# Context products of the routed experts in pieces of four chunks, and the transposes moved beside those pieces

## The edit

In block 0 the four context pieces of a matrix become one piece of 64 matmuls of the same shape as before, behind the four latent pieces of that matrix. A semaphore of its own (used_ctx, raised by 4) tells that it is done and frees the raw places; the latent pieces now free the w_hi/w_lo places (used, by 1). The turns stand ahead of or behind a context piece, and the reads of ScalarE and VectorE are moved to match. In block 1 the two turns of tokens stand in one pair behind the up products and the two of hidden rows in one pair behind the down products, each on its two banks. The number of matmuls, transposes, loads and conversions stays the same.

```diff
@@ -889,7 +890,7 @@
             yield LAST, range(EXP_CHUNKS)
 
 
-        freed = used if context else lo_done
+        freed = used_ctx if context else lo_done
         def bank(g):
             return turned[:, 0 if context else g, :].rearrange("p (k m) -> p k m", k=4)
 
@@ -1004,72 +1005,71 @@
                             for m, (a, w) in enumerate(((tokens_hi, hi), (tokens_hi, lo), (tokens_lo, hi))):
                                 last = nc.tensor.matmul(sums[:, n, :], a[:, k, :], w[:, cols], start=k == 0 and m == 0,
                                                         stop=k == KC - 1 and m == 2)
-                    if not context:
-                        last.then_inc(used, 1)
-
-                def products_ctx(e, t, tokens, c):
-
-                    w = ring.raw[static(e, t) % ring.PLACES]
-                    for kk in range(2):
-                        k = 2 * c + kk
+                    last.then_inc(used, 1)
+
+                def products_ctx(e, t, tokens):
+
+                    for k in range(KC):
+                        w = ring.raw[static(e, t + k // 2) % ring.PLACES]
                         for q in range(GROUPS):
-                            first = D * kk + QUARTER * q
+                            first = D * (k % 2) + QUARTER * q
                             last = nc.tensor.matmul(sum_ctx[GROUP_ROWS * q:GROUP_ROWS * (q + 1), 0, 0:QUARTER],
                                                     tokens[:, k % 2, k // 2, :], w[:, first:first + QUARTER], start=k == 0,
                                                     stop=k == KC - 1)
-                    last.then_inc(used, 1)
+                    last.then_inc(used_ctx, 4)
 
                 for g in range(TURNS):
                     turn_tokens(0, g)
                 for e, steps in rounds(nc.tensor):
                     more, last_round = len(steps) > 8, is_round(e, LAST)
-                    pe.wait_ge(x_ready, e * TURNS + TURNS)
+                    pe.wait_ge(x_ready, e * TURNS + 2)
                     wait(pe, silu_done, e)
                     for t in range(4):
                         products(e, t, x_hi, x_lo, gate_sum, t)
-                        if context:
-                            if t == 0 and more:
-
-                                wait(pe, y_ctx_ready, e - 1)
-                            products_ctx(e, t, x_ctx_t, t)
-                            if t == 0 and more:
-                                turn_hidden(e - 1, 2)
+                    if context:
+                        if more:
+                            turn_hidden(e - 1, 1)
+
+                            wait(pe, y_ctx_ready, e - 1)
+                        pe.wait_ge(x_ready, e * TURNS + 3)
+                        products_ctx(e, 0, x_ctx_t)
+                        if more:
+                            turn_hidden(e - 1, 2)
                     wait(pe, h_made, e * 2)
                     for t in range(4, 8):
                         products(e, t, x_hi, x_lo, up_sum, t - 4)
-                        if context:
-                            if t == 4:
-                                pe.wait_ge(silu_ctx_done, e + 1)
-                            products_ctx(e, t, x_ctx_t, t - 4)
-                        if t >= 6 and not last_round:
-                            turn_tokens(e + 1, t - 6)
+                    if not last_round:
+                        turn_tokens(e + 1, 0)
+                    if context:
+                        pe.wait_ge(silu_ctx_done, e + 1)
+                        products_ctx(e, 4, x_ctx_t)
+                    if not last_round:
+                        turn_tokens(e + 1, 1)
                     if more:
-                        pe.wait_ge(h_ready, e * TURNS)
+                        pe.wait_ge(h_ready, (e - 1) * TURNS + 2)
                         wait(pe, y_ready, e * 2 - 2)
                         for t in range(8, EXP_CHUNKS):
                             products(e, t, h_hi, h_lo, y_sum, t - 8)
-                            if context:
-                                if t == 8:
-                                    pe.wait_ge(h_ctx_made, e + 1)
-                                products_ctx(e, t, h_ctx_t, t - 8)
-                                if t == 8 and not last_round:
-                                    turn_tokens(e + 1, 2)
-                            if t >= 10:
-                                turn_hidden(e, t - 10, e if last_round else e + 1)
-                    else:
-                        if context:
+                    if context:
+                        if not last_round:
                             turn_tokens(e + 1, 2)
-                        for g in range(2):
-                            turn_hidden(e, g, e + 1)
+                        if more:
+                            pe.wait_ge(h_ctx_made, e + 1)
+                            pe.wait_ge(h_ready, e * TURNS)
+                            products_ctx(e, 8, h_ctx_t)
+                    turn_hidden(e, 0, e if last_round else e + 1)
+                    if not context:
+                        turn_hidden(e, 1, e if last_round else e + 1)
                 if context:
+                    turn_hidden(LAST, 1)
                     turn_hidden(LAST, 2)
                     pe.wait_ge(y_ctx_ready, LAST)
                 pe.wait_ge(h_ready, TURNS * EXPERTS)
                 pe.wait_ge(y_ready, 2 * LAST)
+                if context:
+                    products_ctx(EXPERTS, 0, h_ctx_t)
                 for t in range(4):
                     products(EXPERTS, t, h_hi, h_lo, y_sum, t)
-                    if context:
-                        products_ctx(EXPERTS, t, h_ctx_t, t)
 
             @blk.scalar
             def _(act):
@@ -1097,11 +1097,13 @@
 
                 def gate(e):
                     act.wait_ge(used, number(e, 3) + 1)
-                    if context:
-                        wait(act, h_ctx_made, e)
-                        nc.scalar.activation(silu_ctx[:], sum_ctx[:, 0, 0:QUARTER], ACT.Silu).then_inc(silu_ctx_done, 1)
                     wait(act, h_made, e * 2)
                     nc.scalar.activation(silu_g[:], gate_sum[:], ACT.Silu).then_inc(silu_done, 1)
+
+                def gate_ctx(e):
+                    act.wait_ge(used_ctx, number(e, 3) + 1)
+                    wait(act, h_ctx_made, e)
+                    nc.scalar.activation(silu_ctx[:], sum_ctx[:, 0, 0:QUARTER], ACT.Silu).then_inc(silu_ctx_done, 1)
 
                 for t in range(-LEAD, 0):
                     if t == -1:
@@ -1111,16 +1113,30 @@
                 for e, steps in rounds(nc.scalar):
                     first_round, last_round = is_round(e, 0), is_round(e, LAST)
                     for t in steps:
-                        if t < TURNS and not first_round:
-                            hidden_hi(e - 1, t)
+                        if context and not first_round:
+                            if t == 1:
+                                tokens_hi(e, 2)
+                            if t == 2:
+                                hidden_hi(e - 1, 0)
+                            if t == 5:
+                                hidden_hi(e - 1, 1)
+                        if not context and not first_round and t == 1:
+                            hidden_hi(e - 1, 0)
+                            hidden_hi(e - 1, 1)
                         if t == 5:
                             gate(e)
-                        if 8 <= t < 8 + TURNS and not last_round:
-                            tokens_hi(e + 1, t - 8)
+                        if context and t == 6:
+                            gate_ctx(e)
+                            if not first_round:
+                                hidden_hi(e - 1, 2)
+                        if t == 9 and not last_round:
+                            tokens_hi(e + 1, 0)
+                        if t == (10 if context else 9) and not last_round:
+                            tokens_hi(e + 1, 1)
                         weights_hi(e, t)
                     if first_round:
-                        for g in range(TURNS):
-                            tokens_hi(e + 1, g)
+                        tokens_hi(e + 1, 0)
+                        tokens_hi(e + 1, 1)
                 for t in range(EXP_CHUNKS - 8 - LEAD):
                     weights_hi(EXPERTS, t)
                 for g in range(TURNS):
@@ -1145,7 +1161,7 @@
                     nc.vector.tensor_tensor(h_lo[:, ks, :], bank(g), h_hi[:, ks, :].bitcast(F32), ALU.subtract).then_inc(h_ready, 1)
 
                 def product_ctx(e):
-                    dve.wait_ge(used, number(e, 7) + 1)
+                    dve.wait_ge(used_ctx, number(e, 7) + 1)
                     dve.wait_ge(silu_ctx_done, e + 1)
                     wait(dve, h_turned, e * TURNS)
                     nc.vector.tensor_tensor(hidden_ctx[:], sum_ctx[:, 0, 0:QUARTER], silu_ctx[:], ALU.mult).then_inc(h_ctx_made, 1)
@@ -1163,7 +1179,7 @@
```

(53 more changed lines are left out.)

## The program it belongs to

```python
cap = CAPACITY_FACTOR * n // N_EXPERTS          # 128 latent slots, 32 context slots
aff = softmax(h @ w_router)
gates, idx = top_k(swapaxes(aff, 1, 2), cap)
xs = h[idx]                                     # per expert: cap x 1024
a = einsum('becd,edf->becf', xs, w_gate)
up = einsum('becd,edf->becf', xs, w_up)
y = einsum('becf,efd->becd', silu(a) * up, w_down) * gates
out = zeros.at[idx].add(y)
```

## The kernel as it stood

| | before |
|---|---|
| median of 3 runs | 2295.64 us (2293.94 to 2298.41) |
| profiled execution | 2298.43 us, span 2296.5 us |
| PE busy | 2002.5 us (87%) |
| DVE busy | 1525.2 us (66%) |
| ACT busy | 1214.5 us (53%) |
| block 0 experts, 540 to 660 us: PE, DVE, ACT busy | 120.00, 80.81, 64.17 us of 120 |
| the same stretch: granted clock, DMA share | 1.00, 0.87 (282 GB/s) |
| block 1 experts, 1850 to 2000 us: PE, DVE, ACT busy | 150.00, 137.95, 111.68 us of 150 |
| the same stretch: granted clock, DMA share | 1.00, 1.03 (396 GB/s) |
| 300 to 1040 us, ACT w_hi waiting for the context product | 135.2 us, 80 times, longest 2.4 us |

### Profiler output for the unedited kernel

The page is one execution under the profiler, slowest core; times in us unless marked ns, Lnnn a source line. Parts: engine busy times, 40 slices in busy tenths (PEclk is TensorE's granted clock), DMA queues, the critical chain, the costliest instruction groups (busy, mean ns, idle before and its releaser), DMA issues. The chain is left out here.

```text
span 2296.5 us, 29761 instructions
## 1 busy us (share of the span) xinstructions
PE 2002.5 (87%) x11444; PEld 1471.1 (64%) x11444; DVE 1525.2 (66%) x1362; ACT 1214.5 (53%) x1088; POOL 242.2 (11%) x130
## 2 busy tenths in 40 slices
PE   7876799999999999994679999479759999999993
PEld 4653466666666666662368777367447888888882
DVE  1457456666666666662348686542788999999993
ACT  4232455555555555551456767420347777777772
POOL 0000101111111111101001110100001111111110
PEclk9987899999999999997679999789769999999997
DMA  8528978888888888873711212030679999999995
GB/s 311 182 97 307 355 239 284 279 287 279 279 282 279 279 283 280 276 232 91 241 31 33 65 43 86 18 147 0 245 287 346 401 392 391 401 391 391 401 358 165
DMA packets 180917, 558.81 MB, mean 243 GB/s; under 512 B 12063, under 2 KB 35831, under 8 KB 180855
## 3 DMA queue, kind: packets, MB, share of 16 engines
q1 hardware_dynamic: 167415, 516.00, 61.5%
q0 software_dynamic: 13440, 41.95, 7.4%
HBM read 511.78 MB, written 46.14 MB: 243 GB/s over the span
## 5 line engine op out<-in xcount | busy, mean ns | idle before, releaser
L1134 DVE TENSOR_TENSOR moe_w_lo<-row_raw,moe_w_hi 128x2048 fp32r<-128x2048 f32 x192 | 438.3, 2289 | 144.8 <-ACT moe_w_hi L1081 143.4
L1134 DVE TENSOR_TENSOR moe_w_lo<-raw,moe_w_hi 128x2048 fp32r<-128x2048 f32 x192 | 436.0, 2288 | 141.1 <-ACT moe_w_hi L1081 140.8
L1081 ACT ACTIVATE moe_w_hi<-row_raw 128x2048 fp32r<-128x2048 f32 x192 | 367.3, 1913 | 116.9 <-PE moe_sum_ctx L1017 86.9
L1081 ACT ACTIVATE moe_w_hi<-raw 128x2048 fp32r<-128x2048 f32 x192 | 367.0, 1913 | 101.2 <-PE moe_sum_ctx L1017 55.4
L1005 PE MATMUL moe_y_sum<-moe_w_hi,moe_h_hi 128*128 128x512 f32 x512 | 211.1, 412 | 3.6 <-issue 2.8
L1005 PE MATMUL moe_gate_sum<-moe_w_hi,moe_x_hi 128*128 128x512 f32 x512 | 211.4, 413 | 2.0 <-DVE moe_x_lo L1140 1.5
L1005 PE MATMUL moe_up_sum<-moe_w_hi,moe_x_hi 128*128 128x512 f32 x512 | 208.8, 408 | 0.0
L1005 PE MATMUL moe_gate_sum<-moe_w_lo,moe_x_hi 128*128 128x512 f32 x512 | 202.7, 396 | 0.0
L1005 PE MATMUL moe_gate_sum<-moe_w_hi,moe_x_lo 128*128 128x512 f32 x512 | 202.1, 395 | 0.0
L1005 PE MATMUL moe_y_sum<-moe_w_hi,moe_h_lo 128*128 128x512 f32 x512 | 201.6, 394 | 0.0
L1005 PE MATMUL moe_y_sum<-moe_w_lo,moe_h_hi 128*128 128x512 f32 x512 | 201.4, 393 | 0.0
(11 more groups left out here) (266 smaller groups left out, 3320.7 us busy)
## 6 DMA issues: line engine op xcount, KB each, us to landing
raw<-in_moe_w_up SPq DMA_DIRECT2D x122, 1024.0 KB, 7.5
row_raw<-in_moe_w_down SPq DMA_DIRECT2D x96, 1024.0 KB, 7.2
row_raw<-in_moe_w_gate SPq DMA_DIRECT2D x90, 1024.0 KB, 7.5
raw<-in_mod_w SPq DMA_DIRECT2D x48, 1024.0 KB, 7.4
raw<-in_moe_w_gate SPq DMA_DIRECT2D x38, 1024.0 KB, 9.2
raw<-in_moe_w_down SPq DMA_DIRECT2D x32, 1024.0 KB, 8.0
raw<-in_lru_w_in SPq DMA_DIRECT2D x8, 1024.0 KB, 7.6
row_raw<-in_moe_w_up SPq DMA_DIRECT2D x6, 1024.0 KB, 15.4
```

The lines of the kernel that those rows point to most:

```text
L1081: nc.scalar.activation(w_hi[place][:], ring.raw[(static(e, t) + LEAD) % ring.PLACES][:], ACT.Copy)\
L1134: nc.vector.tensor_tensor(w_lo[place][:], ring.raw[(static(e, t) + LEAD) % ring.PLACES][:], w_hi[place][:].bitcast(F32), ALU.subtract).the ...
```

## On the chip

Run time went down by 2.8%.

| | before | after |
|---|---|---|
| median | 2294.79 us (4 runs) | 2232.86 us (2226.06 to 2234.17, 4 runs) |
| ratio after to before | | 0.9721, 95% interval 0.9699 to 0.9744 |
| profiled execution | 2298.43 us, span 2296.5 us | 2226.06 us, span 2224.1 us |
| round of block 0, from gate silu to gate silu | 49.53 us | 46.17 us |
| round of block 1, likewise | 34.56 us | 34.45 us |

The kernel is 62 us (2.8%) faster. The profiled execution after is the fastest of its four, so its span falls by more than the median: 72 us. Part of that lies in stages that the change doesn't touch: from the first norm1a_h to the last MAX8 of block 1's choice the profile after has 589.8 us and the one before 594.0.

What follows compares the result with a forecast made beforehand. The prediction took TensorE to bound both expert stages. It summed -53 us from merging, +7 given back and -3 from block 1 to -49 us, giving 2247 us, with 2236 to 2268 holding it 8 times in 10.

Steps and rivals of the forecast that it cites:

- the main term: Block 0: merging the context pieces saves 1.1 us a matrix on TensorE's path, 53 us over 48 matrices.
- TensorE bounds both expert stages: Both blocks' expert stages: TensorE is busy for all 120 us and all 150 us at full granted clock.
- The price of merging: Block 0: a matrix takes 14.85 us instead of 15.96, each change between the two kinds costing about 0.3 us.
- The turns beside the pieces: Expert stages: 96 turns now border two other kinds of work each, costing an estimated 0.05 us, 5 us together.
- The ends of block 0's stage: Last expert of block 0: its turns stand in a serial chain with nothing beside them, costing some 2 us.
- dropping two entries into latent work a round: Block 1: pairing turns saves 0.13 us an entry, 4 us in 16 rounds, of which half may not come.
- a turn's reads missing the context piece: Reads queue behind a weight conversion; TensorE stands still over 3.5 us a round, its clock falls: 2310 us; slower given 0.04.

## Afterwards

### Why the prediction was wrong: the direction and the main term held, the ends of the stage were missed

**TensorE bounds both expert stages: right.** It is busy for all 120 us and all 150 us of the two stretches before and after, at a granted clock of 1.00. With the earlier freeing of places alone the kernel took 2297.1 us against 2296.8, so what ScalarE waited for in the kernel before (135 us of its time) was not on the path.

**The main cause: fewer changes between the 128-column tiles of the latent products and the 32-column tiles of the context products.** The change takes them from 12 to 3 pairs an expert. The steady round of block 0 falls from 49.53 to 46.17 us, 3.36 us, which is 54 of the 67 us that the two expert stages lose in the traces. Cutting the context pieces of the changed kernel in two brought 17 us back (2249.8 us), cutting them in four brought all of it back (2301.7 us): 0.36 and, without 12.4 us of a wait that short pieces expose, 0.40 us for each pair. With each four context matmuls of 32 weight columns replaced by one of 128, which leaves out three quarters of the context products, 12 times an expert as before, a chunk took 3.64 us instead of 3.99 and the kernel 2234 us: the price belongs to the tile's shape, not to the step from fp32r to f32. The prediction counted these changes, and did not say what in them cost. The trace before shows it in the weight loads: behind such a change the load starts only together with its matmul, after 0.36 to 0.41 us without any load, where between latent matmuls it starts 0.23 us ahead. In the changed kernel the loads pause for 0.41 us between a context piece and a turn of 128 columns too, though both are f32. Whether it is the width of 32 columns or the placing of four such tiles side by side stays open. The Trainium skill, page "TensorEngine Tiling (Array Packing)", section "Key Properties", says that changing the tiling mode, not just the tile, drains TensorE. The trace agrees as far as it shows this: for those 0.36 to 0.41 us no load runs under the matmuls before.

**The price of merging: right in kind, a little low.** The prediction put it at 1.1 us a matrix, 53 us in all, by 0.23 us for a set of four context matmuls. In a piece of 64 the sets start every 0.22 us and the piece takes 3.59 us, not 3.68 plus 0.08 for leaving. The pieces cut in two and in four gave 0.36 to 0.40 us for a pair of changes; three pairs fewer are 1.1 to 1.2 us a matrix, 52 to 58 us over the 48 matrices of the block.

**The turns beside the pieces: about right.** The forecast charged 5 us for turns that stand between two kinds of work. With one context piece a chunk but the new places of the turns, the round was 50.73 us, and 49.9 without the two waits of 0.41 us: 0.4 us over the 49.53 of before, 6 us in 16 rounds. The move of the turns earned nothing by itself in a steady round; what it does is keep their reads off TensorE's path, since a piece of 3.6 us covers a read that one of 1.0 us doesn't.

**The ends of block 0's stage: this step failed, and it is why the time fell below the range.** The forecast had the last expert's chain of turns cost 2 us more. Block 0's stage got 62.6 us shorter, 8.8 more than 16 steady rounds give. About half of that, 4.2 us, is the last expert. The timeline before, where the end of the last down piece of expert 14 is 1.0 us after 1038.29 (in brackets the idle time before a row and what ended it):

```profile
1038.29 1.07 PE L1017 MATMUL moe_sum_ctx<-row_raw,moe_h_ctx_t 128*32 128x256 f32 x16
1039.49 1.91 ACT L1081 ACTIVATE moe_w_hi<-row_raw 128x2048 fp32r<-128x2048 f32 x1 [2.42 <-PE moe_sum_ctx L1017]
1041.43 2.29 DVE L1134 TENSOR_TENSOR moe_w_lo<-row_raw,moe_w_hi 128x2048 fp32r<-128x2048 f32 x1 [2.04 <-ACT moe_w_hi L1081]
...
1044.77 1.12 PE L992 MATMUL moe_turned<-ident,moe_hidden 128*128 128x128 f32 x4 [5.41 <-DVE moe_h_lo L1145]
...
1048.82 0.77 PE L1005 MATMUL moe_y_sum<-moe_w_hi,moe_h_hi 128*128 128x512 f32 x1 [0.83 <-DVE moe_y L1176]
```

And the same place after:

```profile
976.95 3.66 PE L1016 MATMUL moe_sum_ctx<-row_raw,moe_h_ctx_t 128*32 128x256 f32 x64
977.11 1.91 ACT L1081 ACTIVATE moe_w_hi<-row_raw 128x2048 fp32r<-128x2048 f32 x1 [0.80 <-PE moe_y_sum L1006]
979.06 2.29 DVE L1150 TENSOR_TENSOR moe_w_lo<-row_raw,moe_w_hi 128x2048 fp32r<-128x2048 f32 x1 [0.42 <-ACT moe_w_hi L1081]
...
982.61 0.65 PE L993 MATMUL moe_turned<-ident,moe_hidden 128*128 128x128 f32 x4 [1.41 <-DVE moe_h_lo L1161]
...
985.88 6.13 PE L1016 MATMUL moe_sum_ctx<-row_raw,moe_h_ctx_t 128*32 128x256 f32 x64 [0.52 <-issue]
```

Before, the last conversions (1.91 and 2.29 us) ran behind the context piece and in front of the read that the turn waited for: 9.5 us from the end of the piece (1039.3) to the last products. After, they run beside the long piece: 5.3 us (980.5 to 985.9). (The piece at 985.88 takes 6.13 us and not 3.66 because the granted clock is 0.50 from 985 to 990 us.) The serial chain that the forecast priced is there, two waits of 1.4 us between three turns, but it replaces one that was longer: in the kernel before the same two waits took 5.41 and 1.41 us. The earlier freeing alone does little: with the kernel before and only that, the wait was 4.38 instead of 5.41 us. With the changed kernel's order and freeing but the context pieces cut in four it was 3.40 us, cut in two 2.5 us, and whole 1.41 us. A long piece without the earlier freeing was not run. The other half is the first round. There the products ended and the next expert's began 6.5 us later before (turns at 289.27 and 292.63, products at 295.78) and 3.8 us after (285.59, 289.42), since three turns stand there in a row, with two waits for reads, instead of four with three; and TensorE's clock stayed up. The windows before and after at this place (third from the end the granted clock):

```profile
295.00:300.00 5.00, 4.98 (x15) 4.13 (x16) 3.93 (x3) 3.44 (x3) 0.00 (x0) 0.54 0.20 79
```

```profile
290.00:295.00 5.00, 5.00 (x24) 4.10 (x23) 4.33 (x4) 3.17 (x3) 1.84 (x1) 1.00 1.02 415
```

Before, TensorE had been busy for only 1.41 us of 290 to 295 us and then ran mostly at its lower level of 1.2 GHz (0.54): 15 matmuls in 5 us, where 24 fit after at 2.4 GHz (1.00). The round behind it took 1.8 us more than a steady one.

**Block 1: size about right by luck, place wrong.** The forecast took 3 us from dropping two entries into latent work a round. The steady round falls by only 0.11 us, 1.7 us in all, since a pair of turns takes 0.80 us and two single ones 0.72. Another 3.0 us come from the seam behind the first round (27.5 to 24.5 us from one gate silu to the next), where the hidden product on VectorE now stands ahead of the tokens' reads; that move was not run by itself. With block 1 put back as before, its stage took 578.5 us again instead of 573.8 in the trace; the kernel's median (2234.9 against 2232.9 us) does not resolve this.

**The rival, a turn's reads missing the context piece:** it doesn't happen in the changed kernel, where no turn waits in a steady round. It does with one chunk a piece, 0.41 us twice a round and not 3.5.

In sum: 54 us from the steady rounds of block 0 (48 were forecast), 9 from the ends of its stage (2 the other way were forecast) and 5 from block 1 (3 were forecast) make 67 us in the traces; the medians differ by 62. The difference is of the size by which the untouched stages vary from profile to profile (588.4 to 595.7 us from the first norm1a_h to the last MAX8 of block 1's choice). Had the ends of block 0's stage cost 2 us more instead of 9 less, the kernel would by this count have taken about 2244 us, inside the range.

### What to carry to other kernels

Where two kinds of matmul with different weight-tile widths take turns, count the changes and not only the work: run many of one kind, then many of the other, and look in the trace for weight loads that start together with their matmul. A long piece of independent work is also the place for the short chains (transpose, read, transpose) that share one bank, if its length covers the read. And read the first and the last round of a stage by themselves: waits that don't exist in the steady round can be worth as much there as a small change in it, and more when the clock falls behind them.

### What the runs showed that was not expected

- A pair of changes between 128x128 and 128x32 weight tiles costs 0.36 to 0.40 us. A change of data type between tiles of one shape (fp32r to f32 and back) costs about 0.06 us in the kernel with wide context matmuls: 3.64 us a chunk less 12 x 0.227 and 4 x 0.213 us.
- Four f32 matmuls of 32 weight columns side by side take 0.22 us a set, and one of 128 weight columns, also with 256 moving columns, takes 0.21 us: the packing costs next to nothing as long as the tile's shape stays.
- The earlier freeing of converted weights, for which ScalarE waited 135 us, gave nothing in the kernel before (2297.1 us against 2296.8, ratio 0.9998).
